# Delta-rule stage: the products for u move into the next tile's first gap and the interleaved work moves along by one gap

### Which function is being tuned?

```python
a_strict = einsum("bhnid,bhnjd->bhnij", k_beta, k) * decay * strict
t_inv = triangular_solve(eye + a_strict, eye)            # lower, unit diagonal
u = einsum("bhnij,bhnjd->bhnid", t_inv, v_beta)
w = einsum("bhnij,bhnjd->bhnid", t_inv, k_beta * exp(g)[..., None])
qk = einsum("bhnid,bhnjd->bhnij", q, k) * decay
def step(S, inp):                                        # one chunk after the other
    v_new = u_c - w_c @ S
    o = (q_c * exp(g_c)) @ S + qk_c @ v_new
    S = S * exp(g_last) + (k_c * exp(g_last - g_c)).T @ v_new
```

### What was edited?

The list of TensorE, of VectorE and of ScalarE is reordered. `final` is split into `w_products` and `u_products`, with the same instructions and waits, and the products for u of tile t now stand in the next pass, behind that pass's `first(1)`; their copy (`u_part`) moves with them. The parts of the recurrence each stand one gap later. The turn moves from behind `second(2)` to behind `first(4)`, and the products for the masks and the square sums (`q_norm`) swap places. GpSimd's list and the loads are as they were.

```diff
@@ scalar
-            plain(DT, (0, level(1)), (1, strict), (0, level(2)), (-1, out(0)), (1, causal), (0, level(3)), (1, turned), (2, square),
-                  (0, level(4)), (-1, out(1)), (1, row_decay), (0, level(5)), (0, w_part), (2, inverse))
+            plain(DT, (0, level(1)), (1, strict), (0, level(2)), (-1, out(0)), (1, causal), (0, level(3)), (2, square), (0, level(4)),
+                  (1, turned), (-1, out(1)), (1, row_decay), (0, level(5)), (0, w_part), (2, inverse))
@@ vector
-            plain(DT, (-1, values(0)), (0, level(1)), (-1, state(0)), (1, strict), (0, level(2)), (-1, values(1)), (0, level(3)),
-                  (1, attention), (-1, state(1)), (0, level(4)), (2, key_sums), (0, level(5)), (2, query_sums), (0, u_part))
+            plain(DT, (-1, u_part), (0, level(1)), (-1, values(0)), (0, level(2)), (-1, state(0)), (1, strict), (0, level(3)),
+                  (-1, values(1)), (1, attention), (-1, state(1)), (0, level(4)), (2, key_sums), (0, level(5)), (2, query_sums))
@@ tensor
-            def final(t, s, u):
+            def w_products(t, s, u):
                 pe.wait_ge(scaled[s], u + 1)
                 pe.wait_ge(s_ready[1], t)
...
                 m.then_inc(w_done[s], 1)
+
+            def u_products(t, s, u):
                 pe.wait_ge(o_out[1], t)
...
-            plain(DT, (0, first(1)), (-1, predict(0)), (0, second(1)), (-1, update(0)), (0, first(2)), (-1, outputs(0)), (0, second(2)),
-                  (1, turn), (0, first(3)), (-1, predict(1)), (0, second(3)), (-1, update(1)), (0, first(4)), (-1, outputs(1)),
-                  (0, second(4)), (0, first(5)), (2, q_norm), (0, second(5)), (2, products), (0, final))
+            plain(DT, (0, first(1)), (-1, u_products), (0, second(1)), (-1, predict(0)), (0, first(2)), (-1, update(0)), (0, second(2)),
+                  (-1, outputs(0)), (0, first(3)), (-1, predict(1)), (0, second(3)), (-1, update(1)), (0, first(4)), (1, turn),
+                  (0, second(4)), (-1, outputs(1)), (0, first(5)), (2, products), (0, second(5)), (2, q_norm), (0, w_products))
```

### What did one profiled run look like?

How to read it: one execution, slowest core, us unless ns; L and a number is a source line. 1 busy time by engine, 2 the same in 40 slices (tenths; PEclk the granted TensorE clock), 3 DMA queues, 4 the chain that set the end, 5 groups by cost and what they waited for, 6 DMA issues and landing times. The chain is left out here.

```text
span 2946.1 us, 50191 instructions
## 1 busy us (share of the span) xinstructions
PE 2777.2 (94%) x19675; PEld 2417.4 (82%) x19675; DVE 1811.1 (61%) x2759; ACT 1188.2 (40%) x2210; POOL 1145.8 (39%) x1213
## 2 busy tenths in 40 slices
PE   7998979997999899998997799999999999899999
PEld 7997779997899788886885688888788888788887
DVE  3225934444555777777894777667987777543544
ACT  3225722224555555554442433333533333332321
POOL 2534940004788000003551656666666665100000
PEclk9999989998999899999998899999999999999999
DMA  7975953225563123212575523333533333654554
GB/s 270 352 254 169 273 179 113 68 76 133 125 155 75 47 74 95 73 54 97 186 248 176 172 89 102 108 94 106 170 108 107 108 108 117 223 173 138 193 170 144
DMA packets 403282, 421.14 MB, mean 143 GB/s; under 512 B 34075, under 2 KB 325995, under 8 KB 401000
## 3 DMA queue, kind: packets, MB, share of 16 engines
q1 hardware_dynamic: 368400, 298.61, 34.0%
q10 hardware_dynamic: 19944, 66.63, 6.9%
q0 software_dynamic: 14704, 52.69, 5.5%
HBM read 257.51 MB, written 160.34 MB: 142 GB/s over the span
## 5 line engine op out<-in xcount | busy, mean ns | idle before, releaser
L3529 PE MATMUL fu_pM<-fu_us_hi,fu_w_ring 128*128 128x512 f32 x2464 | 773.6, 393 | 14.3 <-DVE fu_us_lo L3364 14.3
L3529 PEld LDWEIGHTS fu_pM<-fu_us_hi,fu_w_ring 128*128 128x128 f32 x2464 | 466.4, 189 | 120.2 <-DVE fu_us_lo L3364 17.4
L3529 PE MATMUL fu_pM<-fu_us_lo,fu_w_ring 128*128 128x512 f32 x1232 | 482.7, 392 | 0.0
L3529 PEld LDWEIGHTS fu_pM<-fu_us_lo,fu_w_ring 128*128 128x128 f32 x1232 | 233.5, 190 | 47.7
L3265 ACT ACTIVATE fu_w_ring<-fu_sw 128x512 fp32r<-128x512 f32 x176 | 111.0, 633 | 329.3 <-PE fu_pM L3529 267.5
L3371 DVE TENSOR_TENSOR fu_w_ring<-fu_sw,fu_w_ring 128x512 fp32r<-128x512 f32 x132 | 140.9, 1067 | 65.8 <-ACT fu_w_ring L3265 65.7
L3371 DVE TENSOR_TENSOR fu_w_ring<-fu_w_raw,fu_w_ring 128x512 fp32r<-128x512 f32 x88 | 107.8, 1225 | 104.7 <-ACT fu_w_ring L3265 104.7
L2998 PE MATMUL fu_pM<-fu_us_hi,fu_w_ring 128*128 128x512 f32 x666 | 168.9, 391 | 1.5 <-DVE fu_w_ring L2921 1.5
L3265 ACT ACTIVATE fu_w_ring<-fu_w_raw 128x512 fp32r<-128x512 f32 x132 | 83.2, 630 | 184.6 <-PE fu_pM L3529 163.1
L3412 DVE SCALAR_TENSOR_TENSOR fu_acc<-fu_gb,fu_taps,fu_acc 128x1024 f32<-128x1024 f32 x88 | 132.9, 1512 | 37.8 <-ACT fu_acc L3306 37.0
L2078 ACT ACTIVATE at_pt_hi<-at_pT 128x512 fp32r<-128x512 f32 (+3 forms) x176 | 92.7, 539 | 143.6 <-PE at_pT L2343 142.7
(11 more groups left out here) (539 smaller groups left out, 7086.2 us busy)
## 6 DMA issues: line engine op xcount, KB each, us to landing
fu_w_ring<-scr_gs ACTq DMA_DIRECT2D x37, 704.0 KB, 4.5
fu_w_raw<-in_w_gate SPq DMA_DIRECT2D x22, 1024.0 KB, 5.5
fu_w_raw<-in_w_up SPq DMA_DIRECT2D x22, 1024.0 KB, 5.4
scr_gs<-fu_sg SPq DMA_DIRECT2D x84, 256.0 KB, 3.2
scr_gs<-fu_acc SPq DMA_DIRECT2D x63, 256.0 KB, 2.9
fu_us_lo<-scr_gs ACTq DMA_DIRECT2D x19, 704.0 KB, 4.5
pj_wd<-in_w_down POOLq DMA_DIRECT2D x11, 1024.0 KB, 9.7
scr_td<-pj_td POOLq DMA_DIRECT2D x11, 1024.0 KB, 7.9
```

The lines of the kernel that those rows point to most:

```text
L3529: p = pe.matmul(bank(2 * n + m, i)[:, :], a[:, k, :], x[:, k, :], start=(k == 0 and n_pass == 0), stop=(k == HALVES_K - 1 and n_pass == 2))
```

### How fast was the old version?

| what | value |
|---|---|
| time, median of 3 runs | 2950.7 us (2945.59 to 2955.57) |
| the profiled execution's own time | 2947.94 us |
| its span | 2946.1 us |
| mean granted TensorE clock of the span | 0.975 |
| TensorE busy over the span | 2777.2 us (94%) |
| delta stage: w products (L1751), first to last start | 720.7 to 966.2 us |
| stretch 735 to 960 us: TensorE busy | 219.54 of 225 us, granted clock 1.00 |
| the same stretch: VectorE, ScalarE, GpSimd busy | 128.16, 128.47, 178.97 us |
| the same stretch: waits of ScalarE (L1603) for the w products | 15 times, one a pass |

### What happened to the run time?

The edit cost 1.5% of the run time.

The kernel after the change takes 2994.10 us (median of 4 runs, 2993.89 to 2995.35), the kernel before 2948.34 us (4 runs); the ratio is 1.0148 with a 95% interval of 1.0133 to 1.0163. The change costs about 46 us. The profiled execution took 2995.35 us and its span is 2993.5 us, against 2946.1 us before: 47.4 us to account for.

What follows compares the result with a forecast made beforehand. It took the stage to be bound by TensorE's list, about 15 us a pass, before the change, and by the longer ring after. 53 us over 15 passes plus about 1 us at the stage's end gave 3003 us, range 2972 to 3018.

Steps and rivals of the forecast that it cites:

- the ring: Loop from turned copy through GpSimd, ScalarE and TensorE to the next turned copy: claimed to take about 18.6 us.
- VectorE's order: Additions now precede state(0) and values(1): claimed waits of 0.8 us at predict(1) and 1.1 us at update(1).
- 10.1 us from the end of the turned copy to the end of the strict decay: GpSimd's unchanged list, then ScalarE's decay: 10.55 us in the profile before, of which 0.46 was idle.
- Second(2) starts 0.5 us behind the end of the strict decay: On TensorE, after ScalarE's copy for level 2, which follows the decay: about 0.5 us later, by estimate.
- The turn stands where outputs(1) stood: In TensorE's list, 4.99 us from second(2) to that place, then about 1.1 us for the turn with its copy.
- A pass grows by about 3.5 us: Each pass of the stage was to grow by about 3.5 us, making 53 us over 15 passes.
- Later stages only shift: Stages after the changed one were claimed to move in time only; no size was given.
- one more slot at the stage's end: At the end of the changed stage, one extra slot was claimed to cost about 1 us.
- The filled gap between second(4) and first(5): The one empty gap in TensorE's list; filling it was estimated to gain roughly 0.5 us a pass.

### Why was the prediction right, and which terms were off?

The kernel got slower by 46 us, and the main cause is the late turn. GpSimd cannot begin the level masks until ScalarE has copied the turned product, its list then runs on to the small scales, ScalarE needs those for the strict decay, and only behind that decay does ScalarE copy for level 2, which TensorE's second(2) and so everything up to the next turn waits for. Before, the turned copy ended 2.68 us behind second(2), and with 10.1 us through GpSimd and ScalarE and 0.2 us to second(2) the ring was 13.0 us long: 2 us of slack in a pass of 15.05 us, the length that 7 of 14 passes had before (called undisturbed below). After, it ends 7.75 us behind second(2), so the ring is 18.0 us long and sets the pass. With only the turn, its copy and the strict product put back, 29 of the 46 us came back. The second cause is VectorE's order, whose two waits lie inside the ring; they also hold the pass at 16.42 us once the turn is back. What single undoings gave back does not add up (29 and 20 us), as each changes what binds next.

Point by point; each gives what was forecast and, behind the colon, what was measured:

- 10.1 us from the end of the turned copy to the end of the strict decay: 10.05 us after the change. This is GpSimd's work plus ScalarE's decay, which the change leaves alone.
- Second(2) starts 0.5 us behind the end of the strict decay: 0.21 us. This term, only estimated, was 0.3 us too long.
- The turn stands where outputs(1) stood, 4.99 us behind second(2), and takes 1.1 us with its copy: the two waits inside left aside, the turn came 5.2 us behind second(2) (6.68 less 0.58 and 0.86), and its copy ended 1.07 us later.
- VectorE's order adds a wait of 0.8 us ahead of predict(1) and of 1.1 us ahead of update(1), inside the ring: both waits came, in those places, as 0.58 and 0.86 us of idle TensorE. When state(0) and values(1) were put ahead of the additions, 20 us came back with the ring still binding, so they do lie inside it.
- The ring takes 18.6 us: 18.01 us. The difference is the 0.3 us of the second point and the 0.4 to 0.5 us by which the two waits were too long, less 0.2 us by which the blocks between were longer.
- A pass grows by about 3.5 us, over 15 passes 53 us: this term was mis-sized. The 14 passes from tile 0 to tile 14 grew by 34.8 us, 2.5 us each, and the 15 to tile 15 by 38.7 us. Part is the ring (18.0 for 18.6); the rest is that passes before averaged 15.5 us and not the 15.05 us of an undisturbed one. Of their extra 6.5 us over 14 passes about 3.8 show as idle TensorE and the rest as blocks of products that took longer; the new passes, which hold over 2 us of idle TensorE each, do not show this extra.
- Later stages only shift, and one more slot at the stage's end costs about 1 us: from tile 16's copy of w to the end of the kernel are 1979.6 us before and 1979.9 after, so both together cost 0.3 us.
- Left out of the sum: the stage's start, +6.1 us. On ScalarE the squares of tile 1 now stand ahead of the turned copy of tile 0, and they wait for tile 1's rows from memory:

```profile
699.40 1.12 PE L1709 MATMUL dn_pB<-cd_ident,dn_nn 64*64 64x64 f32 x16 [3.05 <-DVE dn_nn L1628]
...
705.28 0.63 ACT L1544 ACTIVATE dn_sqk<-dn_kv 128x512 f32<-128x512 f32 x1 [5.44 <-DMA dn_gall<-scr_gcr]
705.82 0.61 ACT L1545 ACTIVATE dn_sqq<-dn_kqT 128x512 f32<-128x512 f32 x1
706.34 0.36 ACT L1580 ACTIVATE dn_nn<-dn_pB 128x256 f32<-128x256 f32 x1
```

  That is the timeline of the kernel after. Before, the same first copy ran at 699.79 us and the wait for the rows (3.93 us) came behind it. With the turned copy again ahead of the squares it ran at 701.04 us, and tile 0's copy of w was back at its old time. Counted from the stage's first instruction, the turned copy accounts for 5.7 of the 6.1 us. TensorE's granted clock also rose later: it was 0.50 (1.2 GHz) up to 710 us in both, and 1.00 (2.4 GHz) from 715 us before and from 725 us after. From 710 to 720 us TensorE was busy 9.6 us before and 5.2 after. What the clock alone cost was not separated; from the turned copy to the copy of w only 0.4 us were added.

- The filled gap between second(4) and first(5) is worth 0.5 us a pass: it was worth 0.44 us, and two other places took more than that. With the causes of both waits taken away, by GpSimd's list and VectorE's both reordered, a pass took 15.35 us undisturbed, 0.3 us more than before. Timeline of the kernel before:

```profile
856.97 0.28 PE L1737 MATMUL dn_pX<-dn_pr,dn_xx 64*64 64x64 f32 x4
...
858.17 0.87 PE L1723 MATMUL dn_pX<-dn_xx,dn_nt 64*64 64x64 f32 x16
858.97 0.63 PE L1689 MATMUL dn_pB<-cd_ones,dn_sqq 128*64 128x1 f32 x16
...
861.68 1.04 PE L1757 MATMUL dn_pU<-dn_vb,dn_xx 64*64 64x128 f32 x16
...
862.56 0.63 PE L1723 MATMUL dn_pX<-dn_xx,dn_nt 64*64 64x64 f32 x16
```

  And of the kernel after with both lists reordered:

```profile
879.36 0.28 PE L1737 MATMUL dn_pX<-dn_pr,dn_xx 64*64 64x64 f32 x4
...
880.29 0.61 PE L1805 MATMUL dn_pU<-dn_vn,dn_qk 64*64 64x128 f32 x8
880.73 0.70 PE L1723 MATMUL dn_pX<-dn_xx,dn_nt 64*64 64x64 f32 x16
...
881.36 1.09 PE L1699 MATMUL dn_pK<-cd_kqT 128*64 128x128 f32 x16
...
884.56 1.04 PE L1759 MATMUL dn_pU<-dn_vb,dn_xx 64*64 64x128 f32 x16
...
885.33 0.43 ACT L1586 ACTIVATE dn_pr<-dn_pX 128x128 f32<-128x128 f32 x2
...
885.73 0.33 PE L1737 MATMUL dn_pX<-dn_pr,dn_xx 64*64 64x64 f32 x4
...
889.72 0.61 PE L1805 MATMUL dn_pU<-dn_vn,dn_qk 64*64 64x128 f32 x8
...
890.60 0.73 PE L1723 MATMUL dn_pX<-dn_xx,dn_nt 64*64 64x64 f32 x16 [0.27 <-issue]
```

  Second(4) and first(5) took 2.00 us before and take 1.56 now, the outputs between them (0.44) left aside. From the products for u to the next block are 1.17 us where 0.88 were: that block is now second(1), and ScalarE's copy for level 1, which stands behind the copy of w and the inverse in its list, comes just ahead of it. And first(3) starts 0.88 us behind outputs(0), against 0.44 us in the kernel after: state(0) now stands ahead of the additions that first(3) waits for. That is -0.44, +0.29 and +0.44 us, together the 0.3 us. The two causes are read from these rows; neither was taken away by itself.

The two errors in size have opposite signs: the passes from tile 0 to tile 15 were forecast at 53 us and cost 38.7, and all that lies outside them was forecast at 1 us and cost 8.7. So it is in part luck that the total, 54 us forecast and 46 measured, is as close as it is. The forecast's own terms also do not give its number: 2950.7 and 54 are 3004.7 us, and 3003 was said.

The Trainium skill ("PSUM — Partial Sum Buffer", Engine vs sequencer instructions) says that the queues of ScalarE, VectorE and GpSimd are strict FIFO. For ScalarE the trace of the kernel after agrees: 0.36 us of turned copy, whose input was there when the turn's products ended at 700.5 us, started at 706.34, behind 5.44 us of idle ScalarE and squares that had nothing to do with it.

### What carries over to other kernels?

When a step moves to a later place in one engine's list, follow what it feeds through every list that was not changed, round to the place where it comes back: where that ring is longer than the busiest engine's list, as here with 18.0 us against 15.05, it is the lower bound of a pass, whatever gaps were filled. Look next at each pair of steps that stands behind one another in a list: a step on which another engine stands idle (here state(0) for 0.58 us and values(1) for 0.86) is worth trying ahead of its neighbour. Putting both ahead took back 20 us here, though, once GpSimd's list was reordered too, the neighbour that was pushed back cost 0.44 us a pass in another place. And read the first pass by itself: a load that the steady passes hide can stand in front of it.

### What was not expected of the hardware?

The kernel before loses time to single stops in which TensorE waits for nothing that the profile shows, in the middle of a block of equal products:

```profile
779.32 0.32 PE L1793 MATMUL dn_pS<-dn_vn,dn_kd 64*64 64x128 f32 x1 [1.17 <-issue]
```

In half of the passes it takes 15.2 to 17.2 us where the others take 15.05, and the stops are part of that. After the change 12 of the 14 passes agree within 0.1 us of 18.0, which fits that each has over 2 us of idle TensorE; with both reorders, where the pass is tight again, the mean stands about 0.5 us over the undisturbed pass (15.8 against 15.35). What stops TensorE there was not found.
